# A hybrid decoder layer: a chunk's recurrence steps in five slots, and slots spread by columns of the dense groups

### Which function is being tuned?

```python
D_MODEL = 2048; SEQ = 2048; BATCH = 4; DEC_BATCH = 128; D_FF = 5632
GLA_HEADS, GLA_DK, GLA_DV = 4, 128, 256
RET_HEADS, RET_DK, RET_DV = 4, 256, 256

def chunked_linear_attention(q, k, v, g, s0, per_dim_decay):
    ...
    def step(S, inp):
        qi, ki, vi, gi = inp
        G = jnp.cumsum(gi, axis=2)
        Glast = G[:, :, -1:, :]
        o_inter = jnp.einsum('bhcd,bhde->bhce', qi * jnp.exp(G), S)
        ...
        o = o_inter + jnp.einsum('bhij,bhje->bhie', scores, vi)
        kd = ki * jnp.exp(Glast - G)
        S_new = jnp.exp(Glast)[:, :, 0, :, None] * S + jnp.einsum('bhcd,bhce->bhde', kd, vi)
        return S_new, o

def mixer(h, ...):
    proj = h @ w_in
    qa, ka, va, gdown, ga, qb, kb, vb, gb, mg = jnp.split(proj, offs, axis=-1)
    ...
    o_a = rmsnorm(o_a) * silu(ga);  y_a = o_a @ w_gla_up
    o_b = head_layernorm(o_b) * silu(gb);  y_b = o_b @ w_ret_up
    m = sigmoid(gate_a) * y_a + sigmoid(gate_b) * y_b
    return m @ w_out, sa, sb

x = x + mixer(rmsnorm(x), ...)
x = x + swiglu(rmsnorm(x), w_ffn_gate, w_ffn_up, w_ffn_down)
```

### What was edited?

A chunk takes five slots instead of four: `kt` stands in the first, `x3` alone in the second, `o` in the third, `kv` and `rs` in the fourth, `on` and `sb` in the fifth. A unit then has 51 slots instead of 43. The samples are spread over 42 of them instead of 34. Slots are dealt out in proportion to a weight of the dense groups passed, 1.0 for V, 2.0 for K of blocks 0 and 1, and 347/256 for the rest, and no longer to their number; the first group still gets none, the second now gets its share.

```diff
@@ slots_of
-    out = [[] for _ in range(43)]
+    out = [[] for _ in range(51)]
...
     for i in range(8):
-        a = 9 + 4 * i
+        a = 9 + 5 * i
         if i == 0:
             out[a].append(("zi", k))
-        out[a] += [("x3", k, i), ("kt", k, i)]
-        out[a + 1].append(("o", k, i))
-        out[a + 2] += [("kv", k, i), ("rs", k, i)]
-        out[a + 3] += [("on", k, i), ("sb", k, i) if i < 7 else ("fin", k)]
+        out[a].append(("kt", k, i))
+        out[a + 1].append(("x3", k, i))
+        out[a + 2].append(("o", k, i))
+        out[a + 3] += [("kv", k, i), ("rs", k, i)]
+        out[a + 4] += [("on", k, i), ("sb", k, i) if i < 7 else ("fin", k)]
     for j in range(n + 2):
-        out[2 + j * 34 // (n + 2)].append(("smp", k, j))
-    out[37].append(("st", k))
-    out[38].append(("rs", k, 8))
-    out[39].append(("on", k, 8))
-    out[42].append(("x3", k, 8))
+        out[2 + j * 42 // (n + 2)].append(("smp", k, j))
+    out[45].append(("st", k))
+    out[46].append(("rs", k, 8))
+    out[47].append(("on", k, 8))
+    out[50].append(("x3", k, 8))
     return out
+def group_time(it):
+    if it[0] == "V":
+        return 1.0
+    return 2.0 if it[0] == "K" and it[2] < 2 else 347.0 / 256
@@ all_items
-        done = 0
+        total = sum(group_time(dense[i]) for i in groups[1:])
+        past, done = 0.0, 0
         for i, item in enumerate(dense):
             out.append(item)
             if k and i in groups:
-                g = groups.index(i)
-                upto = len(slots) if g + 1 == len(groups) else max(0, (g - 1) * len(slots) // (len(groups) - 2))
+                past += group_time(item) if i != groups[0] else 0.0
+                upto = len(slots) if i == groups[-1] else int(past / total * len(slots))
                 for s in slots[done:upto]:
                     out += s
                 done = upto
```

### What did one profiled run look like?

The page is one execution under the profiler, slowest core; times in us unless marked ns, Lnnn a source line. Parts: engine busy times, 40 slices in busy tenths (PEclk is TensorE's granted clock), DMA queues, the critical chain, the costliest instruction groups (busy, mean ns, idle before and its releaser), DMA issues.

```text
span 2358.6 us, 40842 instructions; the slowest of 8 cores (2353.2 to 2358.6 us)
## 1 busy us (share of the span) xinstructions
PE 2203.2 (93%) x15452; PEld 1461.5 (62%) x15452; DVE 789.5 (33%) x1762; ACT 528.6 (22%) x1214; POOL 200.9 (9%) x190
## 2 busy tenths in 40 slices
PE   3789999998999999989999979999999999999993
PEld 2566666665666666656666646666666666666662
DVE  3644545555434323412223441121113111311155
ACT  3323343434535534211111211000100001001031
POOL 0000000000000010211110000010001000100100
PEclk9999999999999999989999989999999999999997
DMA  9547646586455556978878537566756675766466
GB/s 228 158 60 133 116 122 109 131 118 140 87 74 99 88 70 95 136 96 77 81 79 125 66 46 75 66 80 79 79 60 85 71 77 64 91 77 74 57 73 145
DMA packets 393918, 223.38 MB, mean 95 GB/s; under 512 B 139872, under 2 KB 389232, under 8 KB 391408
## 3 DMA queue, kind: packets, MB, share of 16 engines
q0 software_dynamic: 328624, 132.21, 51.4%
q1 hardware_dynamic: 65104, 88.56, 12.8%
HBM read 317.69 MB, written 35.26 MB: 150 GB/s over the span
## 4 chain that ended last, share of the span: by engine, by line
PE 86%; DVE 5%; DMA 5%; issue 2%; ACT 2%; DVEq 0%; SPq 0%; ACTq 0%; POOL 0%; POOLq 0%
PE ps L538 51%; PE ps L732 17%; PE ps L561 7%; PE ps L723 5%; DVE arena L1291 2%; DMA arena<-w_bup 2%; DMA rs<-arena 1%; PE ps L661 1%; PE ps L671 1%; DMA arena<-xp 1%; DMA arena<-w_in 1%; DMA arena<-sr 1%; DVE arena L1036 1%; DVE arena L1026 0%; DVE arena L1240 0%
## 5 line engine op out<-in xcount | busy, mean ns | idle before, releaser
L538 PE MATMUL ps<-arena 128*128 128x346 bf16 (+2 forms) x8144 | 1256.4, 314 | 0.0
L538 PEld LDWEIGHTS ps<-arena 128*128 128x128 bf16 x8144 | 791.1, 98 | 427.3 <-issue 10.0
L732 PE MATMUL ps<-arena 128*128 128x346 bf16 (+1 forms) x2880 | 427.9, 312 | 5.6 <-DVE arena L1313 3.9
L732 PEld LDWEIGHTS ps<-arena 128*128 128x128 bf16 x2880 | 282.0, 98 | 152.1 <-issue 8.4
L561 PE MATMUL ps<-arena 128*128 128x256 bf16 (+1 forms) x2176 | 266.9, 278 | 3.4 <-DVE arena L1036 3.0
L1313 DVE TENSOR_TENSOR arena<-arena,ps 128x348 bf16<-128x348 f32 x132 | 68.1, 516 | 546.2 <-PE ps L538 546.2
L1004 ACT ACTIVATE arena<-ps 128x348 f32<-128x348 f32 x132 | 60.8, 461 | 790.7 <-PE ps L538 790.7
L561 PEld LDWEIGHTS ps<-arena 128*128 128x128 bf16 (+1 forms) x2176 | 207.3, 99 | 48.1 <-issue 21.4
L1273 DVE TENSOR_TENSOR arena<-arena,ps 128x346 f32<-128x346 f32 (+1 forms) x240 | 123.9, 516 | 266.6 <-PE ps L732 266.6
L723 PE MATMUL ps<-arena 128*128 128x346 bf16 (+1 forms) x768 | 121.2, 314 | 13.2 <-DMA arena<-w_bup 11.6
L1265 DVE TENSOR_TENSOR arena<-ps,arena 128x346 f32<-128x346 f32 (+1 forms) x96 | 49.9, 520 | 218.1 <-PE ps L723 214.7
(11 more groups left out here) (110 smaller groups left out, 1270.0 us busy)
## 6 DMA issues: line engine op xcount, KB each, us to landing
arena<-w_in POOLq DMA_DIRECT2D x24, 1024.0 KB, 14.0
arena<-w_fd POOLq DMA_DIRECT2D x32, 704.0 KB, 8.6
arena<-w_in POOLq DMA_DIRECT2D x40, 512.0 KB, 10.5
arena<-w_fg POOLq DMA_DIRECT2D x20, 1024.0 KB, 13.7
arena<-w_fu POOLq DMA_DIRECT2D x20, 1024.0 KB, 16.6
arena<-sr SPq DMA_DIRECT2D x64, 256.0 KB, 3.0
rs<-arena SPq DMA_DIRECT2D x64, 256.0 KB, 3.2
arena<-xoT SPq DMA_DIRECT2D x4, 2080.0 KB, 21.0
```

The source lines that it names most:

```text
L538: ins = pe.matmul(o, lhsT=wv[:, kt, c0:c0 + m], rhs=h[:, kt, :], start=kt == 0, stop=kt == KT - 1)
L732: ins = pe.matmul(o, lhsT=wv[:, kt, (nt % 2) * 128:(nt % 2) * 128 + 128], rhs=MT[:, kt, t0:t1], start=kt == 0, stop=kt == nk - 1)
```

### What were the times without the change?

| | |
|---|---|
| time, median of 3 | 2362.32 us (2360.08 to 2362.73) |
| the profiled execution: time / span of its slowest core | 2360.11 us / 2358.6 us |
| TensorE matmul busy | 2203.2 us, 93% |
| VectorE, ScalarE busy | 789.5 us, 528.6 us |
| cores' spans | 2353.2 to 2358.6 us |
| granted TensorE clock of the cores | 0.98 to 0.983 |

### Did it help?

The edit cost 1.8% of the run time.

| | before | after |
|---|---|---|
| time, median | 2361.2 us (2359.24 to 2362.73) | 2404.11 us (2402.95 to 2404.18) |
| span of the slowest core in the profiled execution | 2358.6 us | 2401.4 us |
| TensorE matmul busy, same 15452 matmuls | 2203.2 us | 2216.5 us |
| first matmul of the merge (all steps done) | 951.29 us | 1000.75 us |
| wait on `w_bup` in the merge | 11.6 us | 5.3 us |

The changed kernel is slower: ratio 1.0179, 95% interval 1.015 to 1.0209. The rows of the table from the second on are those of the slowest core of either kernel. There the steps end 49.5 us later, and 6.3 us of that comes back in a shorter wait for the merge's weights. That wait differs much from core to core, though (5.7 to 11.6 us before, 2.6 to 9.1 after).

A forecast was written before the change was run, and what follows sets the result against it. The prediction took TensorE to bound the kernel where the steps are woven in, with only its waits able to move. Its terms, -9 + 5 - 4 + 4 = -4 us, gave 2358 us, range 2346 to 2369 us.

The forecast's parts named there:

- TensorE's waits decide, the matmuls stay the same: Among the recurrence steps TensorE is the bound; its matmuls stay unchanged, so only its waits, about 31 us, can move.
- Nine of the 10.0 us before `o` go: Output matmuls waiting on copied keys: `kt` and `o` two slots apart nearly always have a group between, saving 9 us.
- Added waits before `kvp`, 5 us: `ktp` and `kvp` in adjacent slots: some 15 more neighbours without a group between, half waiting at 0.58 us, add 5 us.
- The wait on the normalized output, -4 us in the V stretch and +4 us in the crowded stretches: This wait stays, moving to `kt`: 4 us off for the calmer V stretch, 4 us on for G, M and Q.
- The strongest way to slower: In G, M and Q, one group between `o` and next `kt`: 20 us more against 9 saved; slower had chance 0.23.
- -9 + 5 - 4 + 4: Whole kernel: waits before `o`, before `kvp`, then V and crowded stretches, summing to -4 us, hence 2358 us.

### Why was the prediction wrong?

The prediction was 2358 us, 2346 to 2369; the kernel took 2404.11 us, 1.79% slower than before (ratio 1.0179, 1.015 to 1.0209).

**The main cause.** VectorE normalizes a chunk's output (`on`), and TensorE transposes the next chunk's keys (`kt`) into the same PSUM bank, so `kt` waits for `on`. For each of the first three retention heads the new dealing puts the slot of `on` and the next slot, that of `kt`, behind the same K or Q group in four places. VectorE works off its list in order, and that list has the emptying and rotation of this group ahead of `on`. In three of the four places these are four operations of 0.5 to 0.7 us each, and TensorE waits 2.7 to 2.8 us; in the fourth they are two, and it waits 1.7 us. It has next to nothing to do meanwhile, and behind most of the longer waits its clock falls as well.

When VectorE's list alone was reordered, `on` ahead of the rotation and everything else as in the changed kernel, the time fell to 2347.69 us, 0.9963 of before, and the waits before `kt` for a retention head's `on` fell from 38.2 to 5.3 us. The three stretches of a unit's projections that carry these heads' steps, the retention periods, took 332.3 us before the change, 377.3 us after it and 335.1 us so reordered. This one point of order explains 42.2 of the 45.0 us lost there. The steps as a whole end 49.5 us later on the slowest core. The Trainium skill, "PSUM — Partial Sum Buffer", section "Engine vs sequencer instructions", says that "ScalarE/VectorE/GpSimdE queues are strict FIFO"; the trace agrees, one `on` having had its factor from 341.9 us and run at 346.4, although VectorE idled 1.47 us in between.

Point by point:

- *TensorE's waits decide, the matmuls stay the same.* Right for the place, too narrow for the cost. The same matmuls took 13.3 us longer (2216.5 against 2203.2 us), all of it in the three retention periods, where TensorE ran at a lower clock behind the waits (0.96 of full in two of them, 1.00 before).
- *Nine of the 10.0 us before `o` go.* `o`, the output matmuls, waits for the keys that `kt` transposed and ScalarE copied. Right: with `kt` and `o` two slots apart, that wait isn't in the list any more. Putting `kt` one slot later brought it back, at 23.7 us.
- *Added waits before `kvp`, 5 us.* `kvp` multiplies keys that `ktp` transposed and ScalarE copied. Right in kind, half in size: 7.5 to 17.3 us. There were 25 waits instead of 13, at 0.69 us each instead of 0.58. The lists hold 25 pairs of `ktp` and `kvp` without a group between them instead of 14, so eleven were added and not some 15, but every one of the 25 waits, and not half of them.
- *The wait on the normalized output, -4 us in the V stretch and +4 us in the crowded stretches.* This is the step that failed. It was priced by the number of dense groups between `o` and the next `kt`, at the 1.1 us of the old waits, as if only the path through `o`, `rs` and `on` counted. What counts is what VectorE has ahead of `on` when `on` and its reader have no group between them: behind a K or Q group its rotation, behind a V group, which ScalarE empties, nothing of the kind. With slots dealt out by number a retention period had two such places behind V groups, and the waits on `on` came to 1.2 us, against 10.3 us in the changed kernel. In all, the waits on the normalized output grew from 13.3 to 52.0 us.
- *The strongest way to slower: thirty waits of 1.1 us, 2373 us.* The count was right, 30 waits before `kt`, but by luck, for its reason was the distance in groups: with TensorE's list and so that distance unchanged, the reordering left 7 of them. Their length was 52.0 / 30 = 1.7 us, and the clock's share was left out.
- *The sum.* -9 + 5 - 4 + 4 should have read -10.0 + 9.8 + 38.7, with 13.3 us of slower matmuls, less 6.3 us given back at the merge's weights: 45.5 us against 42.8 measured between the spans of the two slowest cores. The last of these terms is uncertain, as that wait differs by 6 us from core to core.

Which half did it: the slots of a chunk set to five but dealt out by number took 1.0003 of before (0.9969 to 1.0037), and four slots dealt out by columns 1.0066 (1.0047 to 1.0086). Neither gives the 1.0179 of both together, since only together do they put four pairs of `on` and its reader behind rotating groups in each of the first three heads: the first half alone puts none there, the second half alone one. The second half isn't small, though: it lost 28.9 us in the three retention periods, by that pair and by two samples' updates behind one K group, and won 16.2 us back behind them.

### What carries over to other kernels?

When a schedule is one list that every engine follows in order, the distance between a producer and its reader isn't the number of slots between them. Ask, for each gap that holds both, what the producer's engine has ahead of it in that gap: work tied to the dense group just run comes first, and the reader's engine idles for all of it. Before spacing slots further, try moving the small step ahead of the bulk work on the producer's list; here that turned a loss of 1.8% into a gain of 0.4% with no change to TensorE's list. How much of that gain the same reordering would bring in the kernel before the change is open. A dense stretch that looks long enough to take two slots is long for TensorE, but it also leaves the longest backlog on the engine that empties it.

### What did the runs show of the hardware?

A wait of TensorE can cost more than itself. After an idle 2.76 us, in the middle of the retention steps, the granted clock was 0.68 of full over the next 5.4 us, and a K group took 5.30 us against 3.62 at full clock; the 512-column matmuls then came every 0.43 us, the pace of the lower of the two levels, 1.2 GHz. By stretch, in the changed kernel:

```profile
336.20:343.90 7.70, 7.70 (x40) 3.37 (x38) 3.74 (x10) 1.83 (x4) 0.00 (x0) 1.00 0.41 132
347.10:352.50 5.40, 5.37 (x20) 2.25 (x21) 0.66 (x2) 0.99 (x2) 0.00 (x0) 0.68 0.30 97
352.50:357.60 5.10, 5.10 (x32) 2.39 (x29) 3.99 (x10) 1.25 (x4) 0.00 (x0) 1.00 0.16 55
473.00:478.40 5.40, 5.36 (x33) 2.76 (x34) 2.09 (x6) 0.99 (x2) 0.00 (x0) 1.00 0.30 97
599.00:1000.00 401.00, 370.04 (x2720) 246.73 (x2720) 148.98 (x431) 171.79 (x482) 27.45 (x26) 1.00 0.53 90
```

Over each of the first two retention periods this made 5.4 to 5.6 us on top of 10.3 us of waits, so these waits were to be priced at about one and a half times their length. It isn't certain at each wait: the same wait of 2.76 us a period later left the clock at 1.00 (the row from 473.00), and that period lost only 2.9 us to slower matmuls. Short waits cost themselves alone: behind the wait of 1.72 us the clock stayed at 1.00, and it averaged 1.00 from 599 to 1000 us, where the 28.7 us of waits before `kt` and `kvp` are at most 1.8 us each. The Trainium skill, "TensorE: Matmul & The Clock Gate", section "What's actually happening", says that "the default state is throttled, and activity releases the throttle"; the rows agree, the clock being back at 1.00 from 352.5 us on, after TensorE had been busy throughout.
